# Moving all woven gate matmuls of a state-space mixer into its head loop

**Profile.** One profiled execution on the slowest core, in us unless ns is written; L12 is line 12 of the kernel. 1 busy time (PEld: TensorE's weight loads), 2 busy tenths in 40 slices (PEclk: granted clock), 3 DMA queues, 4 the chain that ended last, 5 costly groups with the idle time before them and its releaser, 6 DMA issues.

```text
span 1886.2 us, 37923 instructions
## 1 busy us (share of the span) xinstructions
PE 1741.3 (92%) x16237; PEld 1641.6 (87%) x16237; DVE 1308.3 (69%) x1880; ACT 860.5 (46%) x1195; POOL 21.6 (1%) x62
## 2 busy tenths in 40 slices
PE   4998889999969987879999899899999999999999
PEld 3997688999948867569999888799998998889998
DVE  7897885899462757437995444689966986767553
ACT  3663653444231232224443553454434747745542
POOL 4000000000000000000000000000000000000000
PEclk9998989999989999989999999999999999999999
DMA  9562454999604300038997342279973641448551
GB/s 324 161 198 89 170 212 157 330 352 351 208 1 156 126 26 5 3 120 305 345 343 252 110 135 68 90 261 345 345 281 105 186 135 46 144 147 290 180 200 68
DMA packets 217799, 347.40 MB, mean 184 GB/s; under 512 B 8416, under 2 KB 175024, under 8 KB 217632
## 3 DMA queue, kind: packets, MB, share of 16 engines
q1 hardware_dynamic: 215856, 344.22, 53.9%
q10 hardware_dynamic: 1648, 0.43, 0.1%
q0 software_dynamic: 128, 0.33, 0.1%
HBM read 343.91 MB, written 1.05 MB: 183 GB/s over the span
## 4 chain that ended last, share of the span: by engine, by line
PE 85%; DVE 7%; ACT 4%; issue 3%; DMA 1%; POOL 0%; ACTq 0%; DVEq 0%; POOLq 0%
PE psum_dve L435 33%; PE psum_act L435 27%; PE psum_acc L435 24%; DVE arena L1191 1%; DVE w_lo L1220 1%; DMA ring<-in_m_in_w_dram 1%; PE psum_act L438 1%; DMA ring<-in_ada_w_dram 1%; DVE arena L1373 0%; DVE arena L1357 0%; DVE arena L1497 0%; DVE x L1313 0%; ACT w_hi L1708 0%; DVE hT L1291 0%; PE psum_dve L438 0%
## 5 line engine op out<-in xcount | busy, mean ns | idle before, releaser
L1220 DVE TENSOR_TENSOR w_lo<-ring,w_hi 128x1024 fp32r<-128x1024 f32 x424 | 509.3, 1221 | 212.1 <-ACT w_hi L1708 209.0
L1708 ACT ACTIVATE w_hi<-ring 128x1024 fp32r<-128x1024 f32 x424 | 449.7, 1061 | 438.3 <-DMA ring<-in_ffn_w_dram 223.4
L435 PE MATMUL psum_dve<-h_lo,w_hi 128*128 128x256 f32 x1216 | 341.9, 281 | 0.0
L435 PE MATMUL psum_act<-h_lo,w_hi 128*128 128x256 f32 x960 | 274.9, 286 | 0.0
L1191 DVE SCALAR_TENSOR_TENSOR arena<-ring,vcol,arena 128x512 f32<-128x512 f32 x336 | 238.8, 747 | 3.7
L435 PEld LDWEIGHTS psum_dve<-h_lo,w_hi 128*128 128x128 f32 x1216 | 230.2, 189 | 0.0
L435 PE MATMUL psum_act<-h_hi_ffn,w_hi 128*128 128x256 f32 x704 | 200.7, 285 | 19.4 <-DVE w_lo L1220 11.1
L435 PE MATMUL psum_act<-h_hi_ffn,w_lo 128*128 128x256 f32 x704 | 200.2, 284 | 0.0
L435 PE MATMUL psum_acc<-g_hi,w_hi 128*128 128x256 f32 x704 | 199.5, 283 | 0.0
L435 PE MATMUL psum_dve<-h_hi_ffn,w_hi 128*128 128x256 f32 x704 | 197.3, 280 | 0.0
L435 PE MATMUL psum_acc<-g_lo,w_hi 128*128 128x256 f32 x704 | 197.3, 280 | 0.0
(11 more groups left out here) (305 smaller groups left out, 3432.7 us busy)
## 6 DMA issues: line engine op xcount, KB each, us to landing
ring<-in_ffn_w_dram SPq DMA_DIRECT2D x132, 1024.0 KB, 6.8
ring<-in_ada_w_dram SPq DMA_DIRECT2D x96, 1024.0 KB, 7.0
ring<-in_m_in_w_dram SPq DMA_DIRECT2D x48, 1024.0 KB, 5.4
ring<-in_m_out_w_dram SPq DMA_DIRECT2D x16, 1024.0 KB, 4.9
ring<-in_r_w_rkv_dram SPq DMA_DIRECT2D x12, 1024.0 KB, 5.1
ring<-in_f_qkvf_w_dram SPq DMA_DIRECT2D x12, 1024.0 KB, 5.3
ring<-in_r_out_w_dram SPq DMA_DIRECT2D x4, 1024.0 KB, 4.8
ring<-in_f_out_w_dram SPq DMA_DIRECT2D x4, 1024.0 KB, 4.9
```

The costliest lines, as they stand in the source:

```text
L435: return nc.tensor.matmul(o, l, r, start=start, stop=stop, skip_group_check=True)
L1220: tell(V.tensor_tensor(o, raw, hi, ALU.subtract), split_ready, hold=False)
L1708: tell(A(o, raw, ACT.Copy), hi_ready)
```

**Starting point.**

| | us |
|---|---|
| median of three runs | 1894.96 (1892.52 to 1897.79) |
| profiled execution, its own time | 1888.21 |
| its span in the trace | 1886.2 |
| TensorE matmul busy | 1741.3 (92%) |
| VectorE busy | 1308.3 (69%) |
| ScalarE busy | 860.5 (46%) |

**Task.**

```python
def mamba2_mixer(h, in_w, conv_w, conv_b, dt_bias, A_log, d_skip, norm_w, out_w):
    z, xbc, dt = jnp.split(h @ in_w, [M_D_INNER, M_D_INNER + M_CONV_DIM], axis=-1)
    xbc = jax.nn.silu(causal_depthwise_conv(xbc, conv_w, conv_b))
    xs, Bm, Cm = jnp.split(xbc, ...)            # 32 heads of 64, 8 groups, state 128
    dt = jax.nn.softplus((dt + dt_bias).astype(jnp.float32))
    A = -jnp.exp(A_log.astype(jnp.float32))
    y = ssd_chunked(xs, dt, A, Bm, Cm) + xs * d_skip[:, None]
    yg = (y.reshape(b, s, M_D_INNER) * jax.nn.silu(z)).reshape(b, s, M_GROUPS, -1)
    yg = rms_norm(yg, norm_w.reshape(M_GROUPS, -1)).reshape(b, s, M_D_INNER)
    return yg @ out_w

# in ssd_chunked, per head:  y = (C B^T  *  exp(segsum(a)), zero above the diagonal)  (x * dt)
```

**Change tried.** All 64 woven steps of a mixer move into the heads, two a head; none is left after the convolution, among the transposes or among the scores. The scores no longer are a stage of their own: score g follows transpose g + 2, its bank belongs to ScalarE, and ScalarE copies it where VectorE multiplied it with a triangle of ones. The decay factor is zero above the diagonal already, because a large negative number is added before its exponential. Two stream calls among the transposes go, and the refill list in the heads grows from four to seven places. In layers 1 to 3 the reduction of the first gate's modulation (part 2) moves from the feed-forward's down projection before to the end of the next norm's sums.

```diff
-REFILL = (5, 12, 19, 26)
+REFILL = (5, 9, 13, 17, 21, 25, 29)
...
         def ffn_reduced(l):
-            return list(zip((2, 4, 6, 8, 11, 16), ffn_parts(l)))
+            return [(k, part) for k, part in zip((2, 4, 6, 8, 11, 16), ffn_parts(l)) if part[1] != 2]
...
                     close_bank("act", last)                      # TensorE, norm
+                    if l and which == 0:
+                        reduce_part(l, 2)
...
-                weave(12)                                        # TensorE, mamba
                 pe.wait_ge(xbc_silu, 16 * o + 8)
+
+                def score(g):
+
+                    b = open_bank("act")
+                    mm(b[:, 0:256], xbcT[:, 16 + g, 0:P], xbcT[:, 24 + g, :])
+                    close_bank("act", mm(b[:, 256:384], xbcT[:, 16 + g, P:S], xbcT[:, 24 + g, P:S]))
                 for j in range(8):
                     b = open_bank("dve")
...
                     if j == 1:
                         running_sums(dtv[:, 4], M_H, 1 if o == 0 else 3)
+                        pe.wait_ge(xbc_silu, 16 * o + 16)
+                    if j >= 2:
+                        score(j - 2)
                     if j == 5:
                         rows_at = sum_rows(m_pieces, 1 + o * 2)
-                    weave(1)
-                note(("score", o))
-                pe.wait_ge(xbc_silu, 16 * o + 16)
-                for g in range(M_G):
-                    b = open_bank("dve")
-                    mm(b[:, 0:256], xbcT[:, 16 + g, 0:P], xbcT[:, 24 + g, :])
-                    close_bank("dve", mm(b[:, 256:384], xbcT[:, 16 + g, P:S], xbcT[:, 24 + g, P:S]))
-                    weave(2 if g < 4 else 1)
+                score(6)
+                score(7)
                 note(("head", o))
                 for h in range(M_H + 4):
...
-                        weave(1)
+                        weave(2)
...
-                    if j == 4:                                   # VectorE, mamba
-                        stream(f0 + 36)
-                    if j == 7:
-                        stream(f0 + 37)
-                for g in range(M_G):
-                    b = take()
-                    give(V.tensor_tensor(scT[:, g, :], b[:, 0:384], upto[:, :], ALU.mult))
...
                 norm(l, 0)                                       # VectorE, layers
+                if l:
+                    reduced_part(l, 2)
...
                 log_exp_table()                                  # ScalarE, mamba
+                for g in range(M_G):
+                    b = take()
+                    give(A(scT[:, g, :], b[:, 0:384], ACT.Copy))
                 for h in range(M_H):
```

**Estimate beforehand.** TensorE was taken as close to bound from convolution to gates in both state-space layers. Layer 0 gains about 7 us, layer 3 about 2 and the moved reduction 4: 13 us less, 1882 us, range 1873 to 1891.

**Effect.** The edit saved 1.2% of the run time.

| | us |
|---|---|
| before, median of 4 runs | 1896.19 (1892.52 to 1897.79) |
| changed, median of 4 runs | 1872.06 (1867.15 to 1876.82) |
| ratio, 95% interval | 0.9875 [0.9845, 0.9906], 18 to 29 us faster |
| profiled execution after, its own time and span | 1873.11, 1871.4 |

The two traces differ by 14.8 us only: the profiled execution of the kernel before took 1888.21 us, less than each of its four timed runs. Over all comparisons of this study the kernel before took 1882.59 to 1899.97 us in 34 runs, so single traces are compared here stage by stage, and totals by ratios.

A forecast was written before the change was run, and what follows sets the result against it.

The forecast's parts named there:

- The step that failed: Behind the heads of both state-space layers: three more weight units already split when the heads end, 5 us gained per layer.
- The other terms: Heads ending 2 us earlier in layer 0 and 3 us later in layer 3, and 4 us from the moved gate reduction.
- the moved steps: In the heads: 32 moved woven gate steps at 0.36 us each lengthen them by 11.5 us per layer.
- the transposes and scores would shrink: Ahead of the heads: score stage gone and layer 0's splits and sum moved; heads start 14.5 us earlier in layer 0, 8.5 in layer 3.
- -2 and +3: End of the heads, after both shifts: 2 us earlier in layer 0 and 3 us later in layer 3.
- the lower clock in the transposes: Idling after the convolution leaves TensorE at its lower clock for some transposes; said to be included, no separate size.
- moving the reduction of the gate's modulation: Three layers: 1.68 us of TensorE leaves the down projection for the norm's wait; up to 5 us, 4 counted.
- The way to the other side: Both layers: head 5's splits and sum stop TensorE 7 us, clock low through transposes and scores; some 16 us more, about 1898.

**Why the prediction was right in direction and too small.**

**The main cause.** The change makes the kernel 24 us faster (ratio 0.9875 [0.9845, 0.9906]), and the largest part of this comes from the longer refill list. The list names the heads at which ScalarE and VectorE split one more weight unit (into a rounded high part and the rest) ahead of the stage that follows; with seven places in place of four, three more units are split when the heads end. With the list alone lengthened in the kernel before, the ratio was 0.9936 [0.9914, 0.9958], 12 us; with the list alone cut back in the changed kernel, the ratio was only 0.9963 [0.9942, 0.9983], about 17 us of the gain gone. The stretch from the heads' last product to ScalarE's activation of the first unwoven gate is 7.2 us in every trace with the long list and 11.8 to 14.0 in every one without.

**The step that failed is the size of that term.** The prediction gave the list 5 us in each layer, 10 in all, for the idle time and the lower clock of one wait behind the heads. The traces show 12.5 to 16.5. The first wait alone held 6.7 and 5.7 us: in the kernel before TensorE stopped there for 3.3 us in the middle of a gate until a split was done and worked at half clock for 3.4 and 6.8 us behind it; with the long list the stretch is 7.2 us at full clock. In layer 0 a second wait follows, for which the prediction had no term. With the short list the chain of waits there runs from a split into a transfer of weights of 5.7 to 7.7 us; TensorE waits 1.6 to 2.5 us more and is at half clock for 6.8 us. No trace with the long list has that, and from the gate to the residual layer 0 takes 79.9 to 82.0 us with the long list and 82.0 to 84.0 with the short one. From the end of the heads to the residual the list brought 9.7 us in layer 0 and 6.8 in layer 3 where it was cut back in the changed kernel, and 7.2 and 5.3 where it was added to the kernel before. With that in place of 10 the forecast sum would have been 15.5 to 19.5 us, against the timed interval of 18 to 29: the term explains a part of the miss. The other terms came to 3 us in the forecast, and with the short list the rest of the change was worth 7 us (0.9963, an interval of 3 to 11).

**Steps that held.** The forecast said that the moved steps, three matmuls of a gate each, would be paid in the heads at 0.36 us each, 11.5 us a layer; the heads grew by 9.3 and 10.2. It said that the transposes and scores would shrink by 14.5 and 8.5 us; they shrank by 13.3 and 6.7. Of the 13.3, 3 us depend on the granted clock: three traces of this stage as it was before took 26.0 and 26.0 us at 0.80, and 22.9 at 1.00. So moving all woven steps and dissolving the score stage cancel within a few microseconds: the net is about -1 to -4 us in layer 0 and +3.5 in layer 3, where -2 and +3 were forecast. (For layer 0 the forecast's own terms, 14.5 us less and 11.5 more, make -3 and not -2.)

**Within that trade, three parts.** The scores were better given to ScalarE: with VectorE multiplying them by the triangle of ones, in its own banks, the stage was 4.1 and 2.8 us longer and the ratio 0.9934. Twelve of the steps behind the convolution were better left there: with twelve put back and the seven refill places moved to suit, the stretch from the first transpose to the last head fell by 2.4 us in layer 0 and 5.4 in layer 3, and the kernel took 1862.91 us (0.9842 [0.9812, 0.9873]; that this total is better than the change's is likely, not shown). The third part is argued and not shown: two steps a head give TensorE work while VectorE splits. In the kernel before with the long list, the block of splits in layer 0 was followed by 20.6 us at half clock in the traced execution, and in the changed kernel it was not.

**The clock.** The forecast expected the lower clock in the transposes and said that it was included, without a price of its own. The trace has it: after a wait of 6.04 us TensorE worked at a granted 0.50 (1.2 GHz). In layer 3 the transposes were granted 1.00 in all four traces with twelve of the steps in the gap ahead of them and 0.77 to 0.81 in the four without; in layer 0 two of the four with them still stood at 0.80. The Trainium skill, "TensorE: Matmul & The Clock Gate", part 1, says that the gate passes four or all eight of eight pulses according to how busy TensorE has been. The rows agree: stretches stand at 0.50 or 1.00, and values between belong to windows that hold both.

**The reduction.** The forecast counted 4 us for moving the reduction of the gate's modulation out of the feed-forwards' down projections. Alone it measured 3.6 us faster, with an interval that includes zero (0.9981 [0.9956, 1.0007]); over eight traces, feed-forwards 0 to 2 are 6.1 us shorter on average with it (594.5 to 598.9 against 600.0 to 606.8).

**The fear that did not come.** The way to the other side, 1898 us, was that three splits and a modulation sum at head 5 stop TensorE for all of their 7 us, with the clock low through transposes and scores. The block at head 5 did hold VectorE and ScalarE in layer 0, from 164.3 to 181.1, but TensorE was busy for 15.5 of these 16.8 us at full clock.

**What stays open.** The two traces account for 14.8 us of the timed 18 to 29, and for some 17 if layer 3's feed-forward, which the change leaves alone and which took 2.4 us longer in the trace of the changed kernel, is set aside. The kernel before varies by 17 us between its runs, and its trace took less than its timed runs, so the rest is not assigned. Nor do the ratios add up: cutting the list back costs about 17 us and putting the reduction back about 11, together more than the 24 that the change gave, so a difference of two ratios is good to several microseconds only.

**What to carry to other kernels.**

In this kernel, how far ahead the operand preparation stood when a stage ended was worth more (12 to 17 us) than where the filler matmuls stood (for all that moved a net of -4 to +3.5 us a layer, for the twelve steps put back 2.4 and 5.4). Price such a lead by the whole following stage and the transfers that wait for its splits, not by the first wait, and look for slack on the preparing engines in the stage before. Moving filler from one stage to another gains little where TensorE is the engine that ends last in both; it pays in gaps, and here more where the gap also cost the clock (layer 3, 5.4 us for twelve steps). When an engine paces a stage, try its evictions on one that idles, as with the scores here. A mask that a later factor makes redundant can go with them, though no run here dropped the mask alone.

**What the runs showed of the hardware.**

A run of the same matmuls has a slightly different pitch from execution to execution at the same granted clock. Layer 3's feed-forward, which the change does not touch, by the chain of waits of the kernel before and then of the changed kernel, 48 matmuls each:

```profile
1703.21 5.63 PE psum_act L435 x48
```

```profile
1687.00 5.70 PE psum_act L435 x48
```

That is 117.3 against 118.7 ns from one matmul's start to the next. Each trace has stretches of both kinds, tens of microseconds long and more, in other places each time, and some stand at 120.0. On a feed-forward of 188 us it makes 2 us, so it may be a part of the spread between runs of one kernel; what sets it the traces do not show.
